# The first norm of a decoder block: squares on two engines, their sum on TensorE

### What is the reference?

```python
def rmsnorm(x, g):
    xf = x.astype(jnp.float32)
    y = xf * lax.rsqrt(jnp.mean(xf * xf, axis=-1, keepdims=True) + NORM_EPS)
    return (y * g.astype(jnp.float32)).astype(x.dtype)

h = rmsnorm(x, norm_mix_g[l])      # x is 512 tokens x 1024
proj = h @ w_in[l]                 # 160 of its columns are low-rank (w, a, g)
```

### What does the change do?

The squares of the even chunks stay on ScalarE, and those of the odd chunks go to VectorE. The tile `rs` is gone: TensorE multiplies each tile of 128 channels by 128 tokens of the squares with a column of 1/1024 and adds up over the chunks in PSUM. The opening idle matmuls are 4 instead of 9, and one of 256 columns comes after each odd chunk but the last. The low-rank weights are loaded and split in two halves, the other constants are loaded after the first two weight blocks, and ScalarE's splitting of these blocks moves between its roundings of `h`.

```diff
             pe.wait_ge(idle_ready, 1)
-            idle(9, T)
-            pe.wait_ge(s_first, 32)
+            idle(4, T)
             o = begin("ms1", 0)
-            pe.wait_ge(sum_grown, DC)
-            for t in range(TT):
-                last = mm(o[:, t:t + 1], rs[:, tile(t)], C(C_M1024)[:, 0:1], t == 0, t == TT - 1)
+            for c in range(DC):
+                pe.wait_ge(sq_odd if c % 2 else sq_even, c // 2 + 1)
+                for t in range(TT):
+                    last = mm(o[:, t:t + 1], sq[:, c, tile(t)], per_d[:, :], c == 0 and t == 0,
+                              c == DC - 1 and t == TT - 1)
+                if c < DC - 1 and c % 2:
+                    idle(1, 256)
             last.then_inc(fill_sem("ms1"), 1)
             idle(1, 256)
+            pe.wait_ge(s_first, 32)
             pe.wait_ge(inverse4, 1)
             for t in range(TT):
                 last = pe.transpose(bank[3][:, tile(t)], root4[:, t:t + 1].broadcast_to([P, P]), C(C_ID))
             last.then_inc(rs_spread, 1)
-            idle(3, T)
+            idle(2, 384)
-            pe.wait_ge(wlol_ready, 1)
...
             for c in range(DC):
                 pe.wait_ge(h_high, c + 1)
+                pe.wait_ge(wloh_ready, c // 4 + 1)
                 for o, cols in lora:
                     mm(o, wloH[:, c, cols], hH[:, c, :], c == 0, False)
+                pe.wait_ge(wlol_ready, c // 4 + 1)
+                for o, cols in lora:
                     mm(o, wloL[:, c, cols], hH[:, c, :], False, False)
...
-            sp.dma_start(cst[:, :, :], consts).then_inc(s_first, 16)
+            sp.dma_start(cst[:, C_ID, :], consts[:, C_ID, :]).then_inc(s_first, 16)
             sp.dma_start(vec[:, :], vecs).then_inc(s_first, 16)
-            sp.dma_start(wlo[:, :, :], wlora).then_inc(s_lora, 16)
+            for k in range(2):
+                part = slice(4 * k, 4 * k + 4)
+                sp.dma_start(wlo[:, part, :], wlora[:, part, :]).then_inc(s_lora[k], 16)
             for s in range(2):
                 sp.dma_start(wraw[:, s, :, :], wall[s]).then_inc(w_loaded[s], 16)
+            sp.dma_start(cst[:, 1:, :], consts[:, 1:, :]).then_inc(s_cst, 16)
...
-            for c in range(DC):
-                if c % 2 == 0:
-                    act.wait_ge(s_x[c // 2], 16)
-                fn(sq[:, c, :], xin[:, c, :], ACT.Square).then_inc(sq_ready, 1)
-            act.wait_ge(s_lora, 16)
-            fn(wloH[:, :, :], wlo[:, :, :], ACT.Copy).then_inc(wloh_ready, 1)
+            for c in range(0, DC, 2):
+                act.wait_ge(s_x[c // 2], 16)
+                fn(sq[:, c, :], xin[:, c, :], ACT.Square).then_inc(sq_even, 1)
             wait_filled(act, "ms1")
             act.wait_ge(s_first, 32)
             fn(root4[:, :], ps("ms1")[:, 0:TT], ACT.Sqrt, bias=vc("eps", 0)).then_inc(take_sem("ms1"), 1)
-            split_h(0)
-            split_h(1)
+
+            def lora_high(part):
+                act.wait_ge(s_lora[part], 16)
+                fn(wloH[:, 4 * part:4 * part + 4, :], wlo[:, 4 * part:4 * part + 4, :], ACT.Copy).then_inc(wloh_ready, 1)
+
+            lora_high(0)
             for c in range(DC):
                 act.wait_ge(h_new, c + 1)
                 fn(hH[:, c, :], h[:, c, :], ACT.Copy).then_inc(h_high, 1)
+                if c == 0:
+                    lora_high(1)
+                if c in (3, 6):
+                    split_h(c // 3 - 1)
...
-            dve.wait_ge(sq_ready, 2)
-            tt(rs[:, :], sq[:, 0, :], sq[:, 1, :], ALU.add).then_inc(sum_grown, 2)
-            for c in range(2, DC):
-                dve.wait_ge(sq_ready, c + 1)
-                dve.wait_ge(sum_grown, c)
-                tt(rs[:, :], rs[:, :], sq[:, c, :], ALU.add).then_inc(sum_grown, 1)
+            for c in range(1, DC, 2):
+                dve.wait_ge(s_x[c // 2], 16)
+                tt(sq[:, c, :], xin[:, c, :], xin[:, c, :], ALU.mult).then_inc(sq_odd, 1)
...
-            pool.wait_ge(wloh_ready, 1)
-            pool.tensor_tensor(wloL[:, :, :], wlo[:, :, :], wloH[:, :, :], ALU.subtract).then_inc(wlol_ready, 1)
+            for k in range(2):
+                part = slice(4 * k, 4 * k + 4)
+                pool.wait_ge(wloh_ready, k + 1)
+                pool.tensor_tensor(wloL[:, part, :], wlo[:, part, :], wloH[:, part, :], ALU.subtract).then_inc(
+                    wlol_ready, 1)
```

More of the change, by code:

```diff
@@ L139, in build @@
     root4 = at("root4", 80.90625, [P, TT])
-    rs = at("rs", 179, [P, T])
+    per_d = at("per_d", 80.9375, [P, 1])
     sqk = at("sqk", 181, [P, CB, T])
@@ L337, in build @@
         fills, takes = [0] * 8, [0] * 8
-        s_cst, s_lora, s_small, s_keys = (sem(n) for n in
-                                          ["cst_loaded", "lora_loaded", "small_loaded", "keys_loaded"])
+        s_cst, s_small, s_keys = (sem(n) for n in ["cst_loaded", "small_loaded", "keys_loaded"])
+        s_lora = [sem(f"lora{i}_loaded") for i in range(2)]
         s_x = [sem(f"x{i}_loaded") for i in range(4)]
@@ L348, in build @@
         h_new, h_high, h_split = sem("h_new"), sem("h_high"), sem("h_split")
-        sq_ready = sem("sq_ready")
+        sq_ready, sq_even, sq_odd = sem("sq_ready"), sem("sq_even"), sem("sq_odd")
         xg_high, xg_split = sem("xg_high"), sem("xg_split")
@@ L478, in project, with mean_square @@
                 high_then_low(o, n, xH, xL, 0, 3 * DC, parts).then_inc(fill_sem(name), 1)
-            def mean_square(name, b, total, nth):
+            def mean_square(name, b, total):
                 o = begin(name, b)
-                pe.wait_ge(sum_grown, (nth + 1) * DC)
+                pe.wait_ge(sum_grown, DC)
                 mm(o[:, :], C(C_M1024), total[:, :]).then_inc(filled[b], 1)
@@ L536, in _ @@
             last_b.then_inc(fill_sem("lora_b"), 1)
-            pe.wait_ge(s_cst, 48)
+            pe.wait_ge(s_cst, 64)
             def among(n, k0, k1, small):
@@ L954, in _ @@
                 else:
-                    mean_square("ms2", 7, rs2, 1)
+                    mean_square("ms2", 7, rs2)
             key_scores(2 * PKH - 1)
@@ L1522, in _ @@
                 if d >= 2:
-                    act.wait_ge(sum_grown, DC + d - 1)
+                    act.wait_ge(sum_grown, d - 1)
                 fn(by_tile(sq2[:, d % 2, :]), x1[:, :, d, :], ACT.Square).then_inc(sq_ready, 1)
@@ L1720, in split_l, with grow_sum @@
                     wl_ready, 1)
+            dve.memset(per_d[:, :], 1.0 / D)
             dve.memset(zeros[:, :], 0.0).then_inc(idle_ready, 1)
             dve.memset(glu[:, :, 0:TAPS - 1], 0.0).then_inc(zero_ready, 1)
-            def grow_sum(nth, total, sqt, c):
-                dve.wait_ge(sq_ready, nth * DC + c + 1)
+            def grow_sum(total, sqt, c):
+                dve.wait_ge(sq_ready, c + 1)
                 if c:
-                    dve.wait_ge(sum_grown, nth * DC + c)
+                    dve.wait_ge(sum_grown, c)
                     tt(total[:, :], total[:, :], sqt[:, c % 2, :], ALU.add).then_inc(sum_grown, 1)
@@ L1754, in _ @@
                 split_l(n)
-            dve.wait_ge(s_cst, 48)
+            dve.wait_ge(s_cst, 64)
             def lerp(name, dst, n, mu, part, nth, done):
@@ L2117, in _ @@
                 if d:
-                    grow_sum(1, rs2, sq2, d - 1)
-            grow_sum(1, rs2, sq2, DC - 1)
+                    grow_sum(rs2, sq2, d - 1)
+            grow_sum(rs2, sq2, DC - 1)
             wait_taken(dve, "ms2")
```

### What does the profiler show before the change?

One profiled execution on the slowest core, in us unless ns is written; L12 is line 12 of the kernel. 1 busy time (PEld: TensorE's weight loads), 2 busy tenths in 40 slices (PEclk: granted clock), 3 DMA queues, 4 the chain that ended last, 5 costly groups with the idle time before them and its releaser, 6 DMA issues.

```text
span 1681.6 us, 33582 instructions
## 1 busy us (share of the span) xinstructions
PE 1663.9 (99%) x12009; PEld 1436.3 (85%) x12009; DVE 1433.2 (85%) x2759; ACT 725.0 (43%) x1053; POOL 782.0 (47%) x605
## 2 busy tenths in 40 slices
PE   9999999999999999999999999999999999999998
PEld 6878888788888999999998778888888888888886
DVE  5379989576697999999988799898999999999996
ACT  5555545453332433477773233333333333333333
POOL 0000000010153577698976566565656666555660
PEclk9999999999999999999999999999999999999999
DMA  5221122254322455576779999999999999999992
GB/s 187 87 67 51 47 89 78 83 184 142 115 86 88 135 184 183 180 255 247 255 262 374 401 385 395 395 399 398 395 395 396 399 382 386 383 399 387 389 380 101
DMA packets 163795, 426.42 MB, mean 254 GB/s; under 512 B 14048, under 2 KB 75616, under 8 KB 162048
## 3 DMA queue, kind: packets, MB, share of 16 engines
q1 hardware_dynamic: 114784, 245.96, 40.9%
q0 software_dynamic: 48928, 179.33, 27.6%
HBM read 384.18 MB, written 40.89 MB: 253 GB/s over the span
## 4 chain that ended last, share of the span: by engine, by line
PE 91%; DVE 4%; DMA 2%; ACT 1%; issue 1%; SPq 1%; DVEq 0%; ACTq 0%
PE unit L452 90%; DMA vraw<-v_tab 1%; DVE accs L2306 1%; DVE ring L2291 1%; SPq L1135 1%; DVE oneh L2219 0%; DMA wg<-wst 0%; PE unit L607 0%; DVE vL L2282 0%; DVE af L2271 0%; ACT L1241 0%; DVE aL L2276 0%; DVE uL L2234 0%; ACT uH L1241 0%; ACT ld L1241 0%
## 5 line engine op out<-in xcount | busy, mean ns | idle before, releaser
L452 PE MATMUL unit<-h2H,uH 128*128 128x352 f32 x1024 | 334.7, 328 | 0.2 <-ACTq L1572 0.2
L452 PE MATMUL unit<-h2L,uH 128*128 128x352 f32 x1024 | 328.8, 323 | 0.0
L2437 POOL DMA_INDIRECT ring<-u_tab,idx x128 | 175.7, 1373 | 169.5 <-DVE accs L2306 129.8
L452 PE MATMUL unit<-vH,aH 128*128 128x512 f32 (+1 forms) x768 | 240.4, 394 | 7.6 <-DVE vL L2282 7.6
L452 PE MATMUL unit<-vL,aH 128*128 128x512 f32 (+1 forms) x768 | 242.1, 397 | 0.0
L452 PE MATMUL unit<-vH,aL 128*128 128x512 f32 (+1 forms) x768 | 239.6, 393 | 0.0
L2437 POOL DMA_INDIRECT ring<-v_tab,idx x128 | 162.6, 1270 | 78.9 <-DVE ring L2291 62.7
L452 PEld LDWEIGHTS unit<-h2H,uH 128*128 128x128 f32 x1024 | 192.8, 188 | 4.6 <-issue 0.4
L452 PEld LDWEIGHTS unit<-h2L,uH 128*128 128x128 f32 x1024 | 193.0, 188 | 2.8
L1241 ACT ACTIVATE aH<-af 128x352 fp32r<-128x352 f32 x128 | 63.7, 498 | 299.2 <-DVE af L2271 299.2
L452 PE MATMUL unit<-h2H,uL 128*128 128x352 f32 x1024 | 191.2, 325 | 0.1
(11 more groups left out here) (331 smaller groups left out, 3359.3 us busy)
## 6 DMA issues: line engine op xcount, KB each, us to landing
uraw<-uT SPq DMA_DIRECT2D x128, 512.0 KB, 7.2
vraw<-v_tab SPq DMA_DIRECT2D x128, 512.0 KB, 11.1
wraw<-wall SPq DMA_DIRECT2D x68, 512.0 KB, 3.3
w_dram<-wst SPq DMA_DIRECT2D x11, 2048.0 KB, 6.8
wg<-w_dram SPq DMA_DIRECT2D x30, 704.0 KB, 11.4
g_dram<-ge SPq DMA_DIRECT2D x64, 176.0 KB, 1.9
gl<-g_dram SPq DMA_DIRECT2D x32, 352.0 KB, 14.6
gate_dram<-gst POOLq DMA_DIRECT2D x16, 256.0 KB, 2.3
```

The source lines that it names most:

```text
L452: return pe.matmul(out, lhsT, rhs, start=start, stop=stop, skip_group_check=True)
L2437: pool.indirect_dma_start(out=ring[k][:, :], out_offset=None, in_=(u_tab, v_tab)[half], in_offset=bass.IndirectOffsetOnAxis(ap=rows[:, m:m ...
```

### How fast was the old version?

| | before |
|---|---|
| median of 3 runs | 1683.68 us (1682.53 to 1686.0) |
| profiled execution, its own time | 1683.38 us |
| its span | 1681.6 us |
| TensorE matmuls (PE) busy | 1663.9 us, 99% |
| TensorE weight loads (PEld) busy | 1436.3 us, 85% |
| VectorE (DVE) busy | 1433.2 us, 85% |
| ScalarE (ACT) busy | 725.0 us, 43% |
| GpSimd (POOL) busy | 782.0 us, 47% |
| chain that ended last | PE 91%, DVE 4%, DMA 2% |

### What did the forecast say?

TensorE was taken to bound the kernel (busy 99%): sum about 2.1 us later, some 0.3 us given back, about +2 us; a clock fall, four chances in ten, some 4 us more. Forecast 1686.6 us, range 1682.8 to 1691.0.

### Did it help?

Run time stayed within half a per cent, up by 0.33%.

The changed kernel takes 1688.54 us, the median of 10 runs (1684.74 to 1693.74), against 1683.03 us for the kernel before in runs beside it (10 runs, 1677.44 to 1689.26). The ratio is 1.0033 with a 95% interval of 1.0022 to 1.0044: slower by 5.5 us (1688.54 - 1683.03). The profiled execution took 1689.6 us, with a span of 1687.7 us.

A forecast was written before the change was run, and what follows sets the result against it.

The forecast's parts named there:

- the second case: TensorE's clock falls during the one-column sum: some 4 us more, 1690 us; chance four in ten.
- The kernel passes a delay of TensorE's first useful matmul on to its end: Whole kernel: TensorE is busy 99% of the span, so a delay or gain there reaches the end almost whole.
- The squares are done sooner, but the sum isn't: Opening: last square by about 8.7 us, but the sum on TensorE ends near 14.9 us, before at 12.84.
- The opposite case of the prediction: Opening: weights load faster in a long row, sum ends near 10 us, kernel 1681.0 us; chance of faster 0.09.
- The sum at the high clock, about 2.1 us later than before: Opening: 64 passes about 6.5 us, three idle matmuls about 0.9 us more, from near 7.5 us; ends near 14.9 us.
- The wait that the split weights and the free ScalarE give back, some 0.3 us: Before the low-rank product at 16.06 us: split weights and free ScalarE shorten the wait by some 0.3 us.
- The clock, given four chances in ten: Opening: seven microseconds of one-column work could let TensorE's clock fall, slowing sum and low-rank start, some 4 us more.
- The likelier case: TensorE's clock holds through the sum on TensorE in the opening: the kernel is about 2 us slower.

### Why was the prediction right on the side and short in size?

**The main cause.** The sum of squares became 64 TensorE passes in a row, and it slowed the kernel from 1683.03 to 1688.54 us (ratio 1.0033, 1.0022 to 1.0044). With the old sum put back and all else left changed, the kernel took 1681.88 us (ratio 0.9993, 0.998 to 1.0006); with the sum alone put into the kernel before it took 1688.67 us (ratio 1.0031, 1.0019 to 1.0044). The opening, up to the first matmul behind the low-rank product, ends 6.04 us later. Part of that are the passes themselves, part the fall of TensorE's clock that they bring. With 128 equal columns in place of one in the same 64 passes the clock stayed at 1.00 and the opening ended 2.80 us later than before, which leaves 3.24 us to the fall. The changed kernel's own trace gives an estimate beside it: had all four groups of passes kept the pace of the second, the sum would have ended at 7.01 + 3 x 2.22 + 1.84 = 15.51 us; with the 14.44 us that followed the sum in the run that held the clock (30.40 - 15.96), the opening would have ended at 29.95 us. That is 2.35 us for the passes and 3.69 us for the fall.

**The forecast.** It was 1686.6 us, 2.9 us above the 1683.68 us known then, in a range of 1682.8 to 1691.0 us; the loss measured is 5.5 us. The forecast lies between two cases, about +2 us if the clock holds and 1690 us if it falls, and is neither. What came is the second case, 6.3 us by the prediction (1690 - 1683.68). So the mechanism was foreseen, though as the less likely case, and that the forecast came as near as 1.9 us owes something to standing between the two.

**The kernel passes a delay of TensorE's first useful matmul on to its end: right.** The opening is 6.04 us late (33.64 against 27.60 us) and the median 5.5 us. The delay is still whole well behind the opening: the first matmul that reads `knorm`, a tile of a later step, starts at 76.8 us instead of 70.8; with 128 columns at 73.6 us, with the old sum put back at 70.7 us. One execution can't show the rest of the way: executions of one kernel lie as far apart as 1677.44 to 1689.26 us, so that rests on the medians.

**The squares are done sooner, but the sum isn't: right.** Predicted for the last square was about 8.7 us; it came at 9.36 us, 2.2 us ahead of the old sum's end (11.54 us). TensorE, not the arrival of x, sets the end of the sum: ScalarE's root waited 9.04 us for it. The opposite case of the prediction, a sum that follows the arrival of x and ends near 10 us, did not come. The weights of 128 columns don't load faster in a long row: 16 passes take 8.72 - 7.01 = 1.71 us, 0.107 us each, as the eight of before suggested (0.10).

**The sum at the high clock, about 2.1 us later than before: a little short.** By the estimate above it would have ended at 15.51 us instead of 12.84, 2.7 us later; in the run with 128 columns it ended at 14.01 + 1.95 = 15.96 us, 3.1 us later. The 64 passes took about 0.3 us more than the 6.5 us predicted (0.107 us a pass). Each of the three idle matmuls held the next group up by 0.5 us (9.23 - 8.72), not 0.3; the prediction's own 0.43 us for a pass of 512 columns makes 0.43 us of two passes of 256, and no row of its gives 0.3. Against this the passes began at 7.01 us instead of near 7.5, because TensorE's slow start ended earlier, at 5.73 us instead of about 6.7.

**The wait that the split weights and the free ScalarE give back, some 0.3 us: right.** With the split weights, the later constants and ScalarE's moved splits changed alone, the way from the root to the first low-rank matmul was 2.74 us instead of 3.19, and the low-rank product took 11.65 us instead of 11.54, which leaves 0.34 us. The root came 0.23 us later in that execution, so that its opening ended only 0.11 us earlier (27.49 against 27.60 us), and the time shows nothing of it.

**The clock, given four chances in ten: right in kind and nearly in price, too low in chance.** The likelier case was taken to be a clock that holds, +2 us; it fell. TensorE had run one-column passes from 7.01 us on, with an idle matmul of 256 columns after each 16 passes. The granted clock was 1.00 until 12.0 us, 0.50 from 12.5 to 22.5 us and 0.91 in the half microsecond after. The pass went from 0.107 us to (18.16 - 14.88) / 16 = 0.205 us, which made the last two groups 1.2 and 1.6 us longer (11.45 to 14.88 and 14.88 to 18.16 us, against 2.22 and 1.71), and the transposes, the idle matmuls of zeros and the first low-rank matmuls followed at the low clock. The prediction put 4 us on the fall; it cost 3.2 to 3.7 us. With the same 64 passes on 128 equal columns the kernel took 1685.0 us (ratio 1.0016, 1.0003 to 1.0029). The fall is not the luck of one execution, as far as the mean granted clock of a whole execution can tell: it lies between 0.993 and 0.996 in all 20 runs of the two kernels with one-column passes, and at 0.997 or above in 28 of 29 runs of the kernel before.

The Trainium skill's page "TensorE: Matmul & The Clock Gate" says in its Part 1, on the clock gate, that this gate has only two states, 1.2 and 2.4 GHz. The trace agrees: the stretches of the opening that hold no change of level show 0.50 or 1.00 and nothing between. In its section "LDWEIGHTS" the Trainium skill's page gives a load time that goes by the columns of the weights and not by the contraction, for 128 columns an estimate of 128 / 1.2 = 107 ns. The passes at the high clock agree (0.107 us with one column, 0.111 with 128); at the low clock a pass measured 0.205 us, nearly twice the figure, so there it doesn't give the step.

### What carries over to other kernels?

In a sum over partitions that TensorE takes with the data as weights, each tile of 128 by 128 brings its own weight load, and a pass took nearly as long with one column as with 128 (0.107 and 0.111 us); adding the chunks on VectorE first left eight passes in place of 64. Before work moves to TensorE, count its passes, and ask what the granted clock does under them: TensorE counted as busy for 5.50 of the 5.50 us from 12.5 to 18 us, all of it at half clock. If short passes have to stay, more columns can be nearly free (128 in place of one cost 0.004 us a pass here), and in this kernel the clock held with them.

### What did the runs show of the hardware that was not expected?

- A pass with 128 columns takes hardly longer than one with a single column: (9.14 - 7.36) / 16 = 0.111 against 0.107 us, both with 128x128 weights.
- Three idle matmuls of 256 columns among the one-column passes did not hold the clock (0.50 from 12.5 us on); the same three among passes of 128 columns went with a clock that stayed at 1.00.
- The column of the granted clock misses the slow start. In the changed kernel it reads 1.00 from 1.5 to 5.1 us, although the weight loads of zeros follow each other at 0.85 to 0.86 us there and at 0.43 us later. The row of this stretch, and four from the timeline:

```profile
1.50:5.10 3.60, 3.60 (x5) 1.53 (x6) 0.36 (x2) 1.02 (x3) 0.00 (x0) 1.00 0.92 307
```

```profile
4.21 0.34 PEld L452 LDWEIGHTS unit<-zeros 128*128 128x128 f32 x1 [0.52 <-issue]
...
5.07 0.34 PEld L452 LDWEIGHTS unit<-zeros 128*128 128x128 f32 x1 [0.52 <-issue]
5.73 0.19 PEld L452 LDWEIGHTS unit<-zeros 128*128 128x128 f32 x1 [0.32 <-issue]
6.16 0.19 PEld L452 LDWEIGHTS unit<-zeros 128*128 128x128 f32 x1 [0.24 <-issue]
```
